# Layer 0's first output half as three products of rounded halves

### Which function is being tuned?

```python
for l in range(DEPTH):
    ...
    branch = jnp.einsum('bsnc,ncd->bsnd', ys, w_branch[l])
    gates = jax.nn.sigmoid(gl.reshape(B, S, N_BRANCH, D_MODEL))
    merged = jnp.sum(gates * branch, axis=2)
    h = h + (merged @ w_o[l]).astype(dt)
    hn = rms_norm(h, ffn_norm[l])
    ...
```

### What was edited?

In layer 0 the first output half is multiplied in three products as well. ScalarE rounds its four quarters of weights to `o_hi`, two before and two after it has read out the last turned branch tile; GpSimd subtracts to `ring_lo` ahead of its quarters 4 and 5. TensorE runs the 16 products with `gT_hi` first and the 8 with `gT_lo` last. `o_hi` needs room where `merged` lay, so each tile of `merged` moves, and the router's tables with it. `latent_added` guards the room of two of the `o_hi`. In layer 1 the first half stays one float32 product.

```diff
-    merged = sb("merged", [P, T, D], where=B)
+    merged = [sb(f"merged{t}", [P, 1, D], where=hn_at + 4096 * (1 - t)) for t in range(T)]
...
+    o_hi = [sb(f"o_hi{n}", [P, QUARTER], F32R, where=w) for n, w in enumerate((ec_at, ec_at + 4096, B, B + 4096))]
...
             for n in range(6):
+                for m in range(4 if l == 0 and n == 4 else 0):
+                    pool.wait_ge(s.o_hi_ready, m + 1)
+                    G.tensor_tensor(o_quarter(m, ring_lo)[0], o_quarter(m)[0], o_hi[m][:].bitcast(F32), ALU.subtract)\
+                        .then_inc(s.o_lo_ready, 1)
                 pool.wait_ge(s.k_hi_ready, 8 * l + n + 1)
...
+            def o_high(n):
+
+                src, m = o_quarter(n)
+                act.wait_ge(slot_loaded[m % RING], panel_loaded(m))
+                act.wait_ge(s.latent_added, 1)
+                own.step(A.activation(o_hi[n][:], src, ACT.Copy), s.o_hi_ready)
+
             gate(10)
             gn_root(2, 8)
+            for n in range(2 if l == 0 else 0):
+                o_high(n)
             turned_tile(1)
             gate(11)
+            for n in range(2, 4 if l == 0 else 2):
+                o_high(n)
             merged_out(0)
             merged_high(0)
...
+            def first_outputs(t):
+
+                if l:
+                    read_out(pe, f"gT{t}1.{l}")
+                    project(f"o0{t}.{l}", gT, o_slot, KD, 512, t)
+                    return
+                pe.wait_ge(s.k_x_hi_ready, 2 * t + 2)
+                b, tok = bank(f"o0{t}.0"), slice(t * P, (t + 1) * P)
+                for x in (gT_hi, gT_lo):
+                    if x is gT_lo:
+                        pe.wait_ge(s.m_lo_ready, 2 * t + 2)
+                    for c in range(KD):
+                        cols = slice(512 * (c % 2), 512 * (c % 2) + 512)
+                        ins = M(b[:], x[:, c, tok], o_hi[c // 2][:, cols], start=x is gT_hi and c == 0,
+                                stop=x is gT_lo and c == KD - 1, skip_group_check=True)
+                        if x is gT_hi:
+                            pe.wait_ge(s.o_lo_ready, c // 2 + 1)
+                            M(b[:], x[:, c, tok], o_quarter(c // 2, ring_lo)[0][:, cols], start=False, stop=False,
+                              skip_group_check=True)
+                done(ins)
...
-            read_out(pe, f"gT01.{l}")
             o_slot = panel("o")
             used[0] += 1
-            project(f"o00.{l}", gT, o_slot, KD, 512, 0)
+            first_outputs(0)
             turn_merged(1)
             output_halves(0)
-            read_out(pe, f"gT11.{l}")
-            project(f"o01.{l}", gT, o_slot, KD, 512, 1)
+            first_outputs(1)
```

More of the change, by code:

```diff
@@ L357, in __init__ @@
         self.k_x_lo_ready = new("k_x_lo_ready")
+        self.latent_added = new("latent_added")
+        self.o_hi_ready = new("o_hi_ready")
+        self.o_lo_ready = new("o_lo_ready")
         self.last_y_hi_ready = new("last_y_hi_ready")
@@ L605, in build @@
     weight = tab("weight", [P, T])
-    wide_router = sb("wide_router", [P, KD, GROUP], where=hn_at)
-    fold = sb("fold", [P, NE], where=hn_at + 1024)
-    lT = sb("lT", [P, T, P], where=hn_at + 2048)
+    wide_router = sb("wide_router", [P, KD, GROUP], where=B + 5120)
+    fold = sb("fold", [P, NE], where=B + 6144)
+    lT = sb("lT", [P, T, P], where=B + 6656)
     items = tab("items", [1, 16], I32)
@@ L720, in k_quarter, with o_quarter @@
         return ring[:, m % RING, QUARTER * (n % 4):QUARTER * (n % 4) + QUARTER], m
+    def o_quarter(n, ring=ring):
+        m = PANELS.index(("o", 0, 0, 1))
+        return ring[:, m % RING, QUARTER * n:QUARTER * n + QUARTER], m
     def kind_of(j, last):
@@ L1931, in turn_merged @@
                 for u in range(2):
-                    transpose_tile(f"gT{t}{u}.{l}", merged, t, u, KD)
+                    transpose_tile(f"gT{t}{u}.{l}", merged[t], 0, u, KD)
             last_branch(0, 0)
@@ L2641, in _ @@
                     if n == 3:
-                        step(add_gated(2, 1, 1))
+                        step(add_gated(2, 1, 1), s.latent_added)
                     if n < 3:
@@ L2663, in merge @@
                 settle()
-                step(tt(merged[:, t, 512 * u:512 * u + 512], total, gate, ALU.add), s.merged_done)
+                step(tt(merged[t][:, 0, 512 * u:512 * u + 512], total, gate, ALU.add), s.merged_done)
             parts = [gated(1, u, 0) for u in range(2)]
@@ L2669, in _ @@
             for u in range(2):
-                step(tt(merged[:, 0, 512 * u:512 * u + 512], sigs[0][:, u, 0, :], parts[u], ALU.add), s.merged_done)
+                step(tt(merged[0][:, 0, 512 * u:512 * u + 512], sigs[0][:, u, 0, :], parts[u], ALU.add), s.merged_done)
             merge(0, 1)
```

### What does the profiler show before the change?

How to read it: one execution, slowest core, us unless ns; L and a number is a source line. 1 busy time by engine, 2 the same in 40 slices (tenths; PEclk the granted TensorE clock), 3 DMA queues, 4 the chain that set the end, 5 groups by cost and what they waited for, 6 DMA issues and landing times.

```text
span 1663.6 us, 31419 instructions
## 1 busy us (share of the span) xinstructions
PE 1615.5 (97%) x13950; PEld 953.4 (57%) x13950; DVE 646.9 (39%) x1077; ACT 447.6 (27%) x671; POOL 174.1 (10%) x172
## 2 busy tenths in 40 slices
PE   8999999999999999999999999989999799999997
PEld 7877667788888877776754334323342233423335
DVE  6679767655555669757532010000100001001013
ACT  5567423454344467523310000000000000000001
POOL 1164102200000075100300000000000000000010
PEclk9999999999999999999999999999999999999999
DMA  9745223655445753212899999999999999999897
GB/s 339 247 149 193 87 76 119 214 201 193 167 172 198 230 180 112 102 53 102 338 429 428 429 430 428 429 429 430 429 429 429 430 429 429 430 428 430 373 429 298
DMA packets 84349, 493.54 MB, mean 297 GB/s; under 512 B 5824, under 2 KB 13124, under 8 KB 61000
## 3 DMA queue, kind: packets, MB, share of 16 engines
q1 hardware_dynamic: 79584, 480.65, 71.7%
q0 software_dynamic: 1952, 7.15, 1.1%
q10 hardware_dynamic: 2680, 3.74, 0.7%
HBM read 484.39 MB, written 6.16 MB: 295 GB/s over the span
## 4 chain that ended last, share of the span: by engine, by line
PE 84%; DMA 9%; DVE 3%; ACT 3%; issue 1%; SPq 0%; DVEq 0%; ACTq 0%
PE bank L1489 30%; PE bank L2152 27%; PE bank L2170 11%; DMA slot<-moe_units_dram 9%; PE bank L1721 4%; PE bank L1481 2%; PE bank L1696 2%; PE bank L2112 1%; PE bank L2084 1%; DVE ring_lo L2218 1%; PE bank L1755 1%; DMA h<-x_dram 0%; PE bank L1510 0%; PE bank L2074 0%; PE bank L1646 0%
## 5 line engine op out<-in xcount | busy, mean ns | idle before, releaser
L2152 PE MATMUL bank<-slot,xg 128*32 128x512 f32 (+1 forms) x5120 | 491.9, 541 | 12.5 <-DMA slot<-moe_units_dram 7.5
L2152 PEld LDWEIGHTS bank<-slot,xg 128*32 128x32 f32 x5120 | 169.1, 110 | 321.3 <-issue 289.3
L2170 PE MATMUL bank<-slot,ehT 128*32 128x512 f32 (+1 forms) x2912 | 248.6, 497 | 13.8 <-DMA slot<-moe_units_dram 12.6
L2218 DVE TENSOR_TENSOR ehm<-bank,esg 128x512 f32<-128x512 f32 (+3 forms) x32 | 23.7, 741 | 467.1 <-ACT esg L1392 467.1
L2170 PEld LDWEIGHTS bank<-slot,ehT 128*32 128x32 f32 x2912 | 93.8, 110 | 159.7 <-issue 109.0
L1392 ACT ACTIVATE esg<-bank 128x512 f32<-128x512 f32 (+3 forms) x32 | 20.4, 638 | 498.2 <-PE bank L2152 498.2
L2218 DVE TENSOR_TENSOR ring_lo<-ring,i_hi 128x2048 fp32r<-128x2048 f32 (+2 forms) x36 | 80.4, 2240 | 62.6 <-ACT i_hi L1045 62.6
L3010 DVE COPY ehT<-bank 128x512 f32<-128x512 f32 (+3 forms) x32 | 23.7, 741 | 202.3 <-PE bank L2112 196.6
L2218 DVE TENSOR_TENSOR ring_lo<-ring,f_hi 128x2048 fp32r<-128x2048 f32 (+1 forms) x36 | 75.4, 2112 | 63.4 <-ACT f_hi L1319 63.4
L1489 PE MATMUL bank<-i_hi,ix_hi 128*128 128x512 f32 (+1 forms) x256 | 98.6, 385 | 0.6 <-DVE ring_lo L2218 0.6
L1489 PE MATMUL bank<-i_hi,ix_lo 128*128 128x512 f32 (+1 forms) x256 | 98.4, 385 | 0.0
(11 more groups left out here) (497 smaller groups left out, 2228.4 us busy)
## 6 DMA issues: line engine op xcount, KB each, us to landing
slot<-moe_units_dram SPq DMA_DIRECT2D x166, 2048.0 KB, 31.3
ring<-w_in_dram SPq DMA_DIRECT2D x25, 2048.0 KB, 8.6
ring<-w_branch_dram SPq DMA_DIRECT2D x6, 2048.0 KB, 8.3
ring<-ffn_w_gate_dram SPq DMA_DIRECT2D x5, 2048.0 KB, 7.9
ring<-ffn_w_up_dram SPq DMA_DIRECT2D x5, 2048.0 KB, 7.9
ring<-ffn_w_down_dram SPq DMA_DIRECT2D x5, 2048.0 KB, 8.1
ring<-w_o_dram SPq DMA_DIRECT2D x2, 2048.0 KB, 9.6
ring<-w_o_dram SPq DMA_DIRECT2D x4, 1024.0 KB, 6.6
```

The source lines that it names most:

```text
L2152: ins = M(psum[GROUP * p:GROUP * p + GROUP, to:to + width], xg[:, x, o:o + GROUP], w[:, c, p, :], start=x == 0 and to % 512 == 0, stop=x = ...
L2170: ins = M(psum[to:to + GROUP, o:o + n], ehT[:, x, GROUP * i:GROUP * i + GROUP], w[:, c, c0:c0 + n], start=x == 0, stop=x == 27, skip_group ...
L2218: return V.tensor_tensor(out_, a, b, op)
```

### How long did it take before?

| | us |
|---|---|
| median of 3 runs | 1667.41 (1666.13 to 1668.73) |
| the profiled execution, its own time | 1665.4 |
| its span | 1663.6 |
| TensorE busy | 1615.5 (97%) |
| VectorE busy | 646.9 (39%) |
| ScalarE busy | 447.6 (27%) |
| GpSimd busy | 174.1 (10%) |

### What happened to the run time?

Run time stayed within half a per cent, up by 0.31%.

The changed kernel takes 1672.15 us (median of 8 runs, 1670.80 to 1673.52), the kernel before 1666.98 us (8 runs beside them): 1.0031 times the time, 95% interval 1.0023 to 1.0040. That is 5.2 us slower. The profiled execution took 1673.5 us, its span is 1671.7 us.

What follows compares the result with a forecast made beforehand. TensorE was taken to bound the stretch from the branches' last transposes to the feed-forward part. Terms -2.8 + 3 + 1 + 1 gave about +2 us, perhaps 2 more; forecast 1669.2 us, between 1665.4 and 1672.2.

Steps and rivals of the forecast that it cites:

- Two float32 products of 6.87 us become 5.49 us each: -2.8 us: On TensorE, first output half: two products become three-product ones, saving 2 x 1.38 = 2.8 us, the most the change gives.
- ScalarE's four copies cost nothing: On ScalarE: four added copies of about 1.0 us each fall into its pauses and should cost nothing.
- GpSimd holds VectorE's operations with two SBUF inputs: Where GpSimd works, such VectorE operations end only with GpSimd's: merge 2.28 us, first gT_lo some 2.8, where 0.69 is usual.
- A wait of about 3 us for gT_lo in the first tile: TensorE's new first output starts at about 305, needs gT_lo at 309, gets it at 311.5 to 313: about +3 us.
- About 1 us in the second tile: Second tile: gT_lo, behind the feed-forward subtractions, ended at 321.9 but is needed at 321: about +1 us.
- Perhaps 2 us if the first subtraction catches the last addition to the recurrent output: GpSimd's first new subtraction may catch VectorE's addition at 294.15: perhaps 2 us more, named beside the sum.
- 1 us for merges that GpSimd delays: On VectorE before the output products: the merges come about 1 us later, +1 in the sum.
- The step that failed: TensorE's first-tile wait for gT_lo, counted as about 3 us; the forecast names no slower products behind it.

### Why was the prediction right in its course and short in its size?

The forecast was 1669.2 us, 2.2 above the kernel before, in a range of 1665.4 to 1672.2; the change made it 5.2 us slower, 1672.15. That is inside the range by 0.05 us, where single executions went from 1670.80 to 1673.52, so being inside is luck. It is slower by over 0.2%, to which the forecast had given 0.28; it had given 0.67 to staying within 0.2%.

The main cause: the subtractions on GpSimd hold VectorE, and the change put VectorE's result, gT_lo, on TensorE's path. In the profile of the changed kernel TensorE waited 1.4 us for the recurrent output and 3.4 us for gT_lo of the first tile, and behind that wait it ran at half its clock, which cost another 2.3 to 2.5 us. With GpSimd's six subtractions of that stretch left out (ScalarE wrote stand-ins for the low weights, and the products kept their number), both waits and the lower clock were gone, and the kernel took 1665.39 us beside 1665.57 of the kernel before.

Point by point, for the stretch from the last addition to the recurrent output up to the experts' first long block, where the changed kernel's profile is 6.1 us behind:

- **Two float32 products of 6.87 us become 5.49 us each: -2.8 us.** Right. Without waits the 16 high products and the eight low ones take 3.6 and 1.8 us.
- **ScalarE's four copies cost nothing.** Right: the pairs of 2.0 us lie in its pauses, from 292.83 and 300.25 us on.
- **GpSimd holds VectorE's operations with two SBUF inputs.** Right, and the trace separates them: `sig<-bank,sig`, with one input in PSUM, took 0.64 us each while GpSimd subtracted (296.83, 1.27 us for two), `y_rwkv<-y_rwkv,tmp` 2.76. The Trainium skill says this on the page "SBUF — State Buffer", section "Who interferes with whom": a VectorE instruction with two SBUF inputs contends with a GpSimd instruction that reads SBUF, for an exclusive lock, and the order of issue decides which of the two is blocked. The trace agrees: the addition that met a subtraction 0.2 us after its start took 2.76 us where 0.69 is usual.
- **A wait of about 3 us for gT_lo in the first tile.** Right: 3.41 us. The old subtractions ran from 306.55 to 311.7 us, where the forecast had 305 to 310, and the products began later as well, at 305.71 instead of 305. The wait needs the old subtractions only: with the four new ones left out it was still 2.98 us.
- **About 1 us in the second tile.** Right: a wait of 0.86 us, and about 0.25 us until the products run at their pace again; it was 0.95 without GpSimd's work; there VectorE's feed-forward subtractions stand ahead of gT_lo.
- **Perhaps 2 us if the first subtraction catches the last addition to the recurrent output.** This belonged in the sum. It was caught in all three profiles with the new subtractions (2.75 to 2.76 us), and TensorE's first output product came 1.65 us later, at 305.71 instead of 304.06 us. The trace of the kernel before gave both ends: ScalarE begins a pause at 292.92 us, one copy of 1.0 us follows, and the addition starts at 294.15. The sum held 1 us for merges that GpSimd delays; they did come later, but by 1.65 us and by this addition, so that term was about right by luck.
- **Missing from the sum: the clock.** The step that failed put the wait for gT_lo into the sum at its own length and nothing for what it does to the products behind it. TensorE idled 3.4 us, its granted clock fell to 0.50, and the low products behind it took 3.78 us instead of 2.1 and the transposes 1.9 instead of 1.05. With 14 small products put into the wait the clock stayed at 1.00, and the kernel reached the experts 2.3 us earlier. On the Trainium skill's page "TensorE: Matmul & The Clock Gate", Part 1, an idle TensorE is throttled from 2.4 to 1.2 GHz until it has been busy again; the trace agrees, with 0.50 behind the wait and 1.00 from 318.4 us on.

So the sum should have been -2.8 + 3.4 + 1.1 + 1.65 + 2.5, about 5.9 us, beside 6.1 in the trace. The last 2.5 are the clock by the products' starts in the two kernels (312.91 to 318.05 us takes 5.1 us, where 2.6 are usual); the 14 small products bought 2.3 of them back in the profile, while by the whole times (3.5 us above the kernel before, 2.0 to 5.0, against 5.2, 3.8 to 6.7) the two kernels are not parted. That the clock falls is shown in one profile of the changed kernel, of an execution of 1673.52 us, the slowest of its eight; whether it fell in each of the others is not shown, and the medians are 5.2 us apart.

Open is about 1 us behind that. In the experts' part the weights come at a steady 429 GB/s (DMA share 1.01 from 850 to 1450 us, in the kernel before and the changed one). From its first long block to its last products it took 803.1 to 804.4 us in three profiles with the old products (the kernel before, it without its two subtractions, it with the new places alone) and 804.6 to 805.4 in five with the new. The first three also have a pause of 4.2 to 4.9 us at about 1453 us, behind which the granted clock is 0.50 too, and which a shorter wait for the last weights gives back (38 to 40 us instead of 46 to 47). So the products of the changed kernel are level with those of the kernel before again near the end (the same block of 13.9 us starts at 1592.52 us, before at 1592.81), and yet its profile ends 8.1 us later, after the wait for the last weights: there the delay comes through the transfers. The new places did not do it: with them alone the kernel took 0.9995 times the time before. Why that part differs stays open. With the four new subtractions left out the median stood 4.3 us above the kernel before, where the stretch up to the experts shows 1.8; the 1 us of the experts' part explains some of the rest, and the profiled execution was 1.2 us faster than the median.

### What carries over to other kernels?

A cheaper product may have a new input: ask which engine makes it, what stands ahead of it in that engine's list, and what holds that engine meanwhile. Work given to an idle GpSimd is not free where VectorE is on the path with two SBUF inputs, and a collision that cost nothing before costs in full once someone waits for its result. And a wait of TensorE may cost more than itself: behind one of 3.4 us the products ran at half the clock for another 2.5 us of loss, and small products put into the wait bought 2.3 of it back as far as the experts.

### What did the runs show of the hardware?

The length of one pause alone did not decide whether TensorE's clock fell. In the changed kernel it fell some 2 us into a pause of 3.41 us; with the four new subtractions left out it stayed at 1.00 through a pause of 2.98 us; and among the experts of the kernel before, a pause of only 2.14 us, which ended at 1307.35 us, was followed by 0.50 from 1308.6 us on. What decides it, no run here shows.

VectorE gets its turn between two of GpSimd's instructions. The merge that began at 306.63 us in the changed kernel, under the first of the two old subtractions (306.55 us, 2.41), ended at 309.50, about 0.5 us after that subtraction, although the second was next at 308.90. The second took 2.80 us and held gT_lo, whose first half again ended about 0.5 us behind it, at 312.25.
